# Final normalisation moved to one VectorE pass, and the transposed mix written later, in a gated DeltaNet recurrence

## The edit

Three things are moved. The final normalisation becomes one VectorE instruction, `scalar_tensor_tensor` with two multiplications (x times the row's factor times g_final), in place of one ScalarE and one GpSimd instruction. On TensorE the transposes of mix now stand behind U, and the order of fills follows. On VectorE `turned_mix`, which writes mixT, now stands behind the solver's step and the new `final`.

```diff
--- before.py
+++ after.py
...
@@ -2875,9 +2875,8 @@
         order = [(n, 0) for n in LEVELS]
         for t in range(TILES + 1):
             now, before = t < TILES, t > 0
-            order += [(n, t) for n in ("KS0", "KS1", "QS0", "QS1") if now]
+            order += [(n, t) for n in ("KS0", "KS1", "QS0", "QS1", "U0", "U1") if now]
             order += [(n, t - 1) for n in ("mixT0", "mixT1") if before]
-            order += [(n, t) for n in ("U0", "U1") if now]
             order += [(n, t) for n in ("dS0", "dS1", "AU0", "AU1") if now]
             order += [(n, t - 1) for n in ("y0", "y1") if before]
             order += [(n, t + 1) for n in LEVELS if t + 1 < TILES]
@@ -3093,12 +3092,12 @@
                 pe.wait_ge(qT_in[u], got)
                 for c in GR:
                     products("QS", t, c, lambda h: qT[u][:, h, :], lambda h: S[s][:, h, :])
-                if t >= 1:
-                    turn_mix(t - 1)
                 used(pe, "T64", t)
                 for c in GR:
                     pe.wait_ge(r_ready, 2 * t + c + 1)
                     products("U", t, c, lambda h: TT[u][:, h, :], lambda h: R[:, h, :])
+                if t >= 1:
+                    turn_mix(t - 1)
                 pe.wait_ge(ke_ready, t + 1)
                 for c in GR:
                     used(pe, f"U{c}", t)
@@ -3170,11 +3169,6 @@
                 o, free = take(act, "T64", t)
                 nc.scalar.activation(TT[t % 2][0:64, :, 64:128], view(o, 64)[0:64], ACT.Copy).then_inc(free, 1)
 
-            def normed(t):
-                n = rows(t)
-                act.wait_ge(x2_rstd, t + 1)
-                nc.scalar.activation(yo[:n, :], x[t % 2][:n, :], ACT.Copy, scale=fs[:n, 2:3]).then_inc(x2_normed, 1)
-
             couple32(0)
             join32(0)
             couple64(0)
@@ -3185,8 +3179,6 @@
                     done(act, "AU1", t - 1)
                 for c in GR:
                     evacuate("U", t, c, U)
-                if t >= 2:
-                    normed(t - 2)
                 if t + 1 < TILES:
                     couple32(t + 1)
                 for c in GR:
@@ -3205,9 +3197,7 @@
                     square_x(t - 1)
                 if t - 3 in FIRST:
                     solver.turn(act, FIRST.index(t - 3))
-            normed(TS - 1)
             square_x(TS)
-            normed(TS)
 
         @block.gpsimd
         def _(pool):
@@ -3238,11 +3228,6 @@
                 pool.wait_ge(x2_mean, t + 1)
                 nc.gpsimd.tensor_tensor(fs[:, 2:3], fs[:, 1:2], K["expo"][:, 0:1], ALU.pow).then_inc(x2_rstd, 1)
 
-            def final(t):
-                n = rows(t)
-                pool.wait_ge(x2_normed, t + 1)
-                nc.gpsimd.tensor_tensor(yo[:n, :], yo[:n, :], g_fin[:n, :], ALU.mult).then_inc(y_ready, 1)
-
             prepare(0)
             decay_state(0)
             for t in range(TILES):
@@ -3250,16 +3235,12 @@
                     final_rstd(t - 2)
                 if t + 1 < TILES:
                     prepare(t + 1)
-                if t >= 2:
-                    final(t - 2)
                 pool.wait_ge(o_mean, t + 1)
                 nc.gpsimd.tensor_tensor(ms[:, 2 * GH:], ms[:, GH:2 * GH], K["expo"][:, 0:GH], ALU.pow).then_inc(o_rstd, 1)
                 if t + 1 < TILES:
                     decay_state(t + 1)
             final_rstd(TS - 1)
-            final(TS - 1)
             final_rstd(TS)
-            final(TS)
 
         @block.vector
         def _(dve):
@@ -3277,6 +3258,12 @@
             def mean_x(t):
                 dve.wait_ge(x2_squared, t + 1)
                 nc.vector.tensor_scalar(fs[:, 1:2], fs[:, 0:1], EPS, None, ALU.add).then_inc(x2_mean, 1)
+
+            def final(t):
+                n = rows(t)
+                dve.wait_ge(x2_rstd, t + 1)
+                nc.vector.scalar_tensor_tensor(yo[:n, :], x[t % 2][:n, :], fs[:n, 2:3], g_fin[:n, :],
+                                               ALU.mult, ALU.mult).then_inc(y_ready, 1)
 
             def join32(t):
                 o, free = take(dve, "T32", t)
@@ -3314,11 +3301,13 @@
                     if t >= 1:
                         dve.wait_ge(mix_ready, t)
                     nc.vector.tensor_tensor(o_sb[:, heads(c), :], view(o), over(sx[:, t, 0, heads(c)]), ALU.mult).then_inc(free, 1)
-                if t >= 1:
-                    turned_mix(t - 1)
                 for k, a in enumerate(FIRST):
                     if a <= t < a + 4:
                         solver.step(dve, k, t - a)
+                if t >= 2:
+                    final(t - 2)
+                if t >= 1:
+                    turned_mix(t - 1)
                 for c in GR:
                     o, free = take(dve, f"dS{c}", t)
                     dve.wait_ge(sd_ready, 2 * t + c + 1)
@@ -3339,10 +3328,12 @@
                 if t >= 1:
                     add_y(t - 1, 1)
             mean_x(TS - 1)
+            final(TS - 1)
             turned_mix(TS)
             add_y(TS, 0)
             add_y(TS, 1)
             mean_x(TS)
+            final(TS)
 
 
 OUTPUTS = [("y", (1, SEQ, D)), ("ys", (1, DEC, D)), ("p_kv", (1, SEQ, KVL)), ("p_kr", (1, SEQ, DR)),
```

More of the change, by code:

```diff
@@ L2862, in recur @@
         (cleared, state_set, wk_ready, ke_ready, vb_ready, g_set, sd_ready, r_ready, squared, o_mean, o_rstd,
-         mix_ready, y_gated, x2_ready, x2_squared, x2_mean, x2_rstd, x2_normed, y_ready, y_stored, states_stored) = (
+         mix_ready, y_gated, x2_ready, x2_squared, x2_mean, x2_rstd, y_ready, y_stored, states_stored) = (
             sem(n) for n in ("cleared", "state_set", "wk_ready", "ke_ready", "vb_ready", "g_set", "sd_ready",
                              "r_ready", "squared", "o_mean", "o_rstd", "mix_ready", "y_gated", "x2_ready",
-                             "x2_squared", "x2_mean", "x2_rstd", "x2_normed", "y_ready", "y_stored", "states_stored"))
+                             "x2_squared", "x2_mean", "x2_rstd", "y_ready", "y_stored", "states_stored"))
         ident = K["consts"][:, 0, :]
```

## What the kernel has to compute

```python
def rmsnorm(x, g):
    xf = x.astype(jnp.float32)
    y = xf * lax.rsqrt(jnp.mean(xf * xf, axis=-1, keepdims=True) + EPS)
    return (y * g.astype(jnp.float32)).astype(x.dtype)

def gdn_chunk(S0, inp):
    ...
    sol = lax.linalg.triangular_solve(A + jnp.eye(L, dtype=jnp.float32), rhs,
                                      left_side=True, lower=True, unit_diagonal=True)
    u = sol[..., :dv] - jnp.einsum('bhlk,bhkv->bhlv', sol[..., dv:], S0)
    o = (jnp.exp(G)[..., None] * jnp.einsum('bhlk,bhkv->bhlv', q, S0)
         + jnp.einsum('bhls,bhsv->bhlv', jnp.einsum('bhlk,bhsk->bhls', q, k) * decay, u))
    S1 = (jnp.exp(G[..., -1])[..., None, None] * S0
          + jnp.einsum('bhlk,bhlv->bhkv', k * jnp.exp(G[..., -1:] - G)[..., None], u))
    return S1, o

def gdn_mixer(h, conv_past, S0, w_in, w_conv, a_log, dt_bias, g_out, w_out):
    ...
    o = rmsnorm(o, g_out).astype(dt).reshape(bsz, t, MIX_C) * jax.nn.silu(z)
    return (o @ w_out, xp[:, t:], S1.astype(dt))
...
            x = x + gate * y
        return (rmsnorm(x, g_final), kv_new, kr_new, C1, n1, m1, conv1, S1)
```

## The kernel as it stood

| | us |
|---|---|
| median of 3 runs (3557.72 to 3560.54) | 3557.94 |
| profiled execution, its own time | 3557.94 |
| span of its trace | 3556.4 |
| TensorE busy, whole span | 3369.0 |
| VectorE busy | 1826.4 |
| ScalarE busy | 1130.7 |
| GpSimd busy | 747.5 |

### Its profile

The page is one execution under the profiler, slowest core; times in us unless marked ns, Lnnn a source line. Parts: engine busy times, 40 slices in busy tenths (PEclk is TensorE's granted clock), DMA queues, the critical chain, the costliest instruction groups (busy, mean ns, idle before and its releaser), DMA issues. The chain is left out here.

```text
span 3556.4 us, 49535 instructions
## 1 busy us (share of the span) xinstructions
PE 3369.0 (95%) x18689; PEld 2326.2 (65%) x18689; DVE 1826.4 (51%) x2953; ACT 1130.7 (32%) x3032; POOL 747.5 (21%) x584
## 2 busy tenths in 40 slices
PE   6999999999989999989997899999999988799998
PEld 3555555555556777765553788887778888666665
DVE  3122222222235555545553785867858657567663
ACT  1121211212125555531111452533624355222232
POOL 0000000000020000000000544444434311344352
PEclk9999999999979999999999999999999988799999
DMA  8521222212164100005332444544544379765662
GB/s 288 182 75 58 78 64 70 80 52 80 44 170 103 50 22 22 18 30 190 110 101 67 125 136 131 147 129 116 137 118 134 110 219 253 190 181 148 184 168 62
DMA packets 422193, 412.62 MB, mean 116 GB/s; under 512 B 133300, under 2 KB 356960, under 8 KB 419808
## 3 DMA queue, kind: packets, MB, share of 16 engines
q1 hardware_dynamic: 374888, 366.78, 35.5%
q0 software_dynamic: 6864, 23.47, 2.3%
q10 hardware_dynamic: 40232, 19.55, 2.3%
HBM read 281.72 MB, written 128.01 MB: 115 GB/s over the span
## 5 line engine op out<-in xcount | busy, mean ns | idle before, releaser
L575 PE MATMUL a_bank<-k_big,a_hT 128*128 128x512 f32 x1024 | 444.9, 592 | 0.0
L2342 DVE SCALAR_TENSOR_TENSOR d_cv<-d_xb,k_wconv,d_cv 128x512 f32<-128x512 f32 (+1 forms) x288 | 386.3, 1354 | 11.5 <-ACT d_cv L2193 3.6
L575 PEld LDWEIGHTS a_bank<-k_big,a_hT 128*128 128x128 f32 x1024 | 192.1, 190 | 229.7 <-issue 229.6
L1099 PE MATMUL c_ps<-k_big,c_q 96*128 96x512 f32 (+3 forms) x576 | 235.9, 540 | 0.0
L3077 PE MATMUL r_bank<-k_w_next,r_mixT 128*128 128x512 f32 x512 | 231.9, 601 | 0.0
L1550 PE MATMUL m_bank<-m_w_out,m_mixT 128*128 128x512 f32 x512 | 222.6, 593 | 0.0
L1226 ACT ACTIVATE c_prob<-c_ps,c_negmax 128x1024 f32<-128x1024 f32 (+7 forms) x200 | 170.3, 856 | 50.7 <-DVE c_negmax L1305 32.4
L1308 DVE TENSOR_REDUCE c_part<-c_ps 128x1 f32<-128x1024 f32 (+8 forms) x136 | 129.1, 972 | 102.1 <-PE c_ps L1099 83.3
L535 POOL TENSOR_TENSOR a_xs<-a_xs,k_expo 128x1 f32<-128x1 f32 (+1 forms) x17 | 9.4, 551 | 778.7 <-DVE a_xs L756 778.7
L1550 PEld LDWEIGHTS m_bank<-m_w_out,m_mixT 128*128 128x128 f32 x512 | 96.0, 190 | 115.0 <-issue 115.0
L1198 ACT ACTIVATE c_probT<-c_pst 128x512 f32<-128x512 f32 (+3 forms) x166 | 93.2, 561 | 243.4 <-PE c_pst L1112 242.7
(11 more groups left out here) (427 smaller groups left out, 6345.4 us busy)
## 6 DMA issues: line engine op xcount, KB each, us to landing
k_big<-in_c_w_in SPq DMA_DIRECT2D x64, 1024.0 KB, 6.0
k_n_kv<-scratch_qkv SPq DMA_DIRECT2D x17, 1024.0 KB, 5.3
scratch_qkv<-d_ts SPq DMA_DIRECT2D x64, 256.0 KB, 2.3
a_w_ada<-in_c_w_ada SPq DMA_DIRECT2D x16, 768.0 KB
l_kT<-scratch_g_kT SPq DMA_DIRECT2D x17, 512.0 KB, 5.3
l_qT<-scratch_g_qT SPq DMA_DIRECT2D x17, 512.0 KB, 5.8
k_n_kT<-scratch_g_kT SPq DMA_DIRECT2D x17, 512.0 KB, 6.5
r_qT<-scratch_g_qT SPq DMA_DIRECT2D x17, 512.0 KB, 7.9
```

What stands on the lines that cost most here:

```text
L575: mm = nc.tensor.matmul(o[:n, 0:w], hT[u][:, k, :n], weights[:, k, at:at + w], start=(k == 0), stop=(k == KD - 1))
L1099: mm = nc.tensor.matmul(ps[:, o:o + e - a], q[k % 2][0:DQ, h, :], keys_of(DQ, h, a, e), start=True, stop=True)
L2342: ins = nc.vector.scalar_tensor_tensor(cv[e][:, 0:w], m[:, j:j + w], K["wconv"][:, j * NB + b:j * NB + b + 1], cv[e][:, 0:w], ALU.mult, AL ...
```

## A guess before measuring

The prediction took TensorE to bound the kernel: 3558 us plus 11 x 4.7 = 52 us of waits for mixT, with the tail gaining and losing about 2 us, gave 3610 us. It predicted 3609 us, range 3590 to 3624.

## Timing with the edit

The kernel now needs 2.5% more time.

The changed kernel takes 3647.02 us (median of 4 runs, 3644.28 to 3649.79) against 3559.07 us before, a ratio of 1.0247 (95% interval 1.0229 to 1.0265): 88 us slower. The traced execution took 3641.62 us, with a span of 3640.0 us, 83.6 us above that of before.

A forecast was written before the change was run, and what follows sets the result against it.

The forecast's parts named there:

- the main mechanism: VectorE's queue: with the solver's step and final pass ahead, mixT is written at 3231.0 and TensorE's projection waits 4.8 us.
- the length of the waits: TensorE before the projection, eleven tiles with a step and a mixT: 11 x 4.7 = 52 us of waits.
- a wait was priced at its length alone: TensorE: whatever makes its queue wait is added to the end, 52 us for eleven tiles; its own work stays the same.
- what bounds the stage: Recurrence: TensorE bounds it, busy 29.00 of 29 us in a tile; what leaves ScalarE or GpSimd alone is worth nothing.
- GpSimd's relief would shorten the solver's step: Solver's step on VectorE: perhaps 1.3 us less because GpSimd's pass no longer disturbs it, so mixT comes at 3231.0, not 3232.3.
- By part the waits: TensorE's waits by solver part: some 4, 5 and 6 us for the first three, the fourth like the second.
- The new VectorE pass: Final normalisation as one VectorE pass, about 1.2 to 2 us, ahead of mixT; 1.3 us in the sum for mixT's time.
- The end of the kernel: Tail of the kernel: gains and loses about 2 us.
- The swap of U and the transposes: TensorE's queue: R is ready in time, so the swap brings at most the few tenths of idle time per tile.

## Review

### Why the kernel became slower, and where the prediction was right and wrong

The prediction was 3609 us, from 3590 to 3624; the kernel takes 3647.02 us, against 3559.07 before. The direction was right, and so was the main mechanism, that mixT would come too late. The size was too small: 51 us forecast, 88 measured. Two steps failed: the length of the waits was put too low, and a wait was priced at its length alone.

**The main cause.** VectorE writes mixT, the operand of TensorE's projection, behind the solver's step instead of ahead of it. In the 11 tiles that have both, TensorE waited 66.0 us for it, up to 7.4 us at a time. Moving mixT behind the step in the kernel before, and nothing else, took 3643.21 us (ratio 1.0239, 1.0222 to 1.0257); putting mixT alone back to its place in the changed kernel took 3572.53 us (1.0040). So the order of two items in one engine's queue makes at least 74 of the 88 us, and by itself gives 84.

**Right: what bounds the stage.** The prediction read TensorE as busy for the whole tile of 29 us, so that each wait goes to the end and relief of ScalarE and GpSimd is worth nothing. The tiles without a solver step kept 28.9 us.

**Wrong: that GpSimd's relief would shorten the solver's step.** The prediction took 1.3 us off the step because GpSimd's final multiplication was gone, and put the waits at 52 us, where 66.0 were measured. The step with the solver's second part, from which it worked, took 9.33 us after the change and 9.45 before, and TensorE waited 6.1 us behind it instead of the 4.8 forecast. The product that GpSimd's final multiplication had slowed did get shorter (2.37 to 1.03 us). But now starting earlier, the step runs beside GpSimd's multiplications of the next tile's k and v, and its first product took 2.30 us instead of 1.05. The step with the third part went from 10.88 to 10.49 us; that with the fourth grew from 9.51 to 10.73, as its first product went from 1.93 to 3.17 us. With GpSimd's multiplications of k and v moved to a later place in the changed kernel, the first products of 512, 1024 and 2048 elements took 1.08, 1.92 and 3.78 us instead of 2.30, 3.17 and 4.99, the waits fell from 66.0 to 47.9 us, and the kernel took 3623.36 us (1.0178). The Trainium skill, SBUF — State Buffer, section "Who interferes with whom", says that VectorE with two SBUF inputs and a GpSimd instruction that reads SBUF block each other, as they share one port pair for whole instructions. By that rule, an earlier step only trades one GpSimd neighbour for another, and the trace agrees: 2.30 us for the first product beside GpSimd's pass, 1.08 without it.

By part the waits were 3.6, 6.1, 7.3 and 7.4 us, where 4, 5, 6 and 5 were forecast; the fourth was taken to be like the second, which it was only before the change. One tile with the second part waited just 2.5 us: it is the first of the eleven, and has neither the new pass nor a GpSimd pass beside its step. Part of the miss is arithmetic: waits of 4, 5, 6 and 5 us add up to 56 us over the eleven tiles, not 52.

**Missed: the lower granted clock behind a wait.** The sum priced a wait at its own length. But after a wait TensorE also ran part of the projection at the lower of its two levels, 1.2 instead of 2.4 GHz: rows of 128x512 took up to 1193 ns in place of 592. In the first 4.15 us behind a wait of 6.15 us the mean granted clock was 0.53 of full speed, then 1.00. In ten tiles the 16 rows behind a wait of 3.6 to 7.4 us took 8.5 to 10.1 us in place of 7.13; those behind the one wait of 2.5 us took 7.11. In sum the projections took 250.6 us against 231.9. That is 18.7 us that the prediction did not have. With extra matmuls whose result nobody reads in place of most of each wait, mixT came no earlier, the projections took 231.6 us, and the kernel took 3622.16 us (1.0182), some 23 us less while doing 65 us more work. A first version with twice the extra matmuls took 3678.95 us, as they ran over the end of the waits; the projections took 230.8 us. The Trainium skill, TensorE: Matmul & The Clock Gate, section "HAM oscillation — how this bites in real kernels", describes the pattern for waits for a DMA: a wait in every tile of the loop makes TensorE start each one at the half clock. By it the price of a wait is its length plus a slow start, and the trace agrees with 1.7 us in the mean over 11 tiles (18.7 / 11).

**The new VectorE pass.** The prediction charged 1.3 us of it to each wait. It took 1.28 us. But with mixT moved late in the kernel before, where the normalisation is still with ScalarE and GpSimd, the waits were already 63.5 us. The VectorE pass in place of GpSimd's added only 2.5 us in all, as GpSimd's had slowed the solver (3.46 us for a product that takes 1.89 without it). What the prediction did not see is a second limit: with mixT early and the pass still ahead of the state's sum, TensorE's `join32` waited 10.7 us for the PSUM bank that this sum frees, and the kernel stayed 13.7 us above the one before. With the pass behind the sum it took 3560.29 us (1.0008, 0.9998 to 1.0018). In the changed kernel TensorE shows no such wait, as there its projection ahead of `join32` starts later.

**The end of the kernel** went nearly as forecast, by about 2 us each way: the last wait for mixT grew from 2.5 to 4.5 us, the last normalisation shrank from 4.16 to 1.89 us. Not forecast was that the last projection took 9.83 us instead of 8.78.

**The swap of U and the transposes** was forecast to bring a few tenths per tile. Tiles without a step went from 29.06 to 28.92 us, 0.14 us each. The swap was not run alone. In both kernels with mixT early, VectorE stood idle for 0.97 us before mixT, so whether the swap is a gain in the tiles with a step stays open.

**Where a difference stays open.** Medians of the changed kernel and of the one with GpSimd's multiplications of k and v moved differ by some 24 us, their traced executions (3641.62 and 3627.86 us) by 13.7, their waits by 18.1. Part of this lies ahead of the recurrence's first projection: the last TensorE work before it starts at 3080.68 us in the one trace and at 3084.78 in the other. From there to the end the traces differ by 17.8 us, which is near the 18.1 us of waits less the 1.4 us by which the projections got longer. What makes the medians differ by more isn't settled.

### What to carry to other kernels

When one engine sets the time of a stage, go through what it consumes, and keep each producer ahead of every long item in its own engine's queue that nothing is waiting for: here 7 to 12 us of solver work ahead of a 1.4 us operand cost 84 us in 11 tiles. Count the slack in both directions, for the operand and for every PSUM bank that is filled next. Price a wait of TensorE at more than its length (here by 1.7 us in the mean, though by nothing behind the shortest), and do not book as a gain the absence of one neighbour on a shared resource before looking at who runs there at the item's new time.

### What the runs showed of the hardware

- The clock's price doesn't follow the length of the wait. In the kernel with GpSimd's passes moved, the 16 projection rows took 7.10 us behind waits of 0.85 and 1.02 us, as without one, and 10.08 behind one of 4.11 us. They took 8.63 us behind a wait of 2.24 us there, but 7.11 us behind one of 2.47 us in the changed kernel, and 8.71 behind one of 7.30 us. With mixT early and the pass ahead of the state's sum, eight rows took 5.40 us instead of 3.70 behind a wait of 1.90 us, and 3.70 behind one of 1.69.
- When a VectorE product with two SBUF inputs and a GpSimd pass over SBUF overlap, the one that starts second is delayed. In the kernel before, the product started just ahead of GpSimd's pass and took 1.05 us, and the pass took 2.80 us where it takes 1.90 without such a neighbour:

```profile
3221.49 1.05 DVE L2483 TENSOR_TENSOR r_prod<-r_B,r_T 128x512 f32<-128x512 f32 x1
3221.51 2.80 POOL L3227 TENSOR_TENSOR k_n_kv<-k_n_kv,k_nk 128x1024 f32<-128x1024 f32 x1
```

  In the changed kernel GpSimd's first pass started ahead, took 1.90 us, and the same product took 2.30:

```profile
3246.71 1.90 POOL L3216 TENSOR_TENSOR k_n_kv<-k_n_kv,r_wk 128x1024 f32<-128x1024 f32 x1
3247.23 2.30 DVE L2483 TENSOR_TENSOR r_prod<-r_B,r_T 128x512 f32<-128x512 f32 x1
```

  A 2048-element product that started between GpSimd's two passes took 4.99 us instead of 3.78, and the second pass 5.41 instead of 1.90.
- Waiting was dearer than working: extra matmuls that nobody reads, in place of 64 of 66 us of waits, made the changed kernel 23 us faster.
